# The attention takes over PSUM banks of the projections one at a time, and rotation and transposes move into its first rounds

### Which function is being tuned?

```python
px = modulate(rmsnorm(x, norm_mix[l]), m[:, :, 3], m[:, :, 4]) @ w_mix_in[l]
pc = modulate(rmsnorm(ctx, norm_mix[l]), mc[:, :, 3], mc[:, :, 4]) @ w_mix_in[l]
q, k, v, gb, gc, u = split_heads(px, q_norm[l], k_norm[l])
qc, kc, vc, gbc, gcc, uc = split_heads(pc, q_norm[l], k_norm[l])
a = latent_attention(apply_rope(q, cos, sin), apply_rope(k, cos, sin), v, kc, vc)
sc = gb * short_conv3(gc * u, conv_w[l])
mix = jnp.concatenate([rmsnorm(a, attn_out_norm[l]), rmsnorm(sc, conv_out_norm[l])], axis=-1)
x = x + m[:, :, 5] * (mix @ w_mix_out[l])
```

### What was edited?

The final rotation and the value transposes leave the list of the projections. The transposes now stand in the rounds 0 and 2 of the attention, the rotation of key unit 5 in round 3; all three use bank 6. The wait for all pairs ahead of the first score is gone: the attention's ring goes on with the three pairs other than pair 3, in the order that they have at that point, and each use waits for its bank's last user. Round 2 has two tiles and round 3 has four; in the rounds 5, 13, 21 and 29 the value matmuls stand between the first and the second tile and one tile stands behind the transposes. The two sets of temporaries of the head norms change places in memory, so that the second one lives on while the attention starts, and the raw values have a place in it.

```diff
@@ -248,7 +248,7 @@
             if ev[3] == 3 and i >= 1:
                 out.append(("ones", i - 1))
             out.append(ev)
-    return out + [("rot", 5), ("vturn",)]
+    return out
 
 
 def attention_order():
@@ -258,12 +258,19 @@
         if n + 1 < 32:
             out.append(("score", n + 1))
         h = n // 4 - 1
-        if n >= 4 and n % 4 < 3:
-            out.append(("value", h, n % 4))
+        values = [("value", h, n % 4)] if n >= 4 and n % 4 < 3 else []
         if 0 <= n < 32:
-            out += fills[3 * n:3 * n + 2]
-            out.append(("turn", n))
-            out += fills[3 * n + 2:3 * n + 3]
+
+            tiles = fills[3 * n - (n == 3):3 * n + 3 - (n == 2)]
+            if n == 0:
+                out += tiles[0:2] + [("vturn", 0)] + tiles[2:] + [("turn", n)]
+            elif n % 8 == 5:
+                out += tiles[0:1] + values + tiles[1:2] + [("turn", n)] + tiles[2:]
+            else:
+                out += {2: [("vturn", 1)], 3: [("rot", 5)]}.get(n, values)
+                out += tiles[0:2 + (n == 3)] + [("turn", n)] + tiles[2 + (n == 3):]
+        else:
+            out += values
         if n in (12, 20, 28):
             out.append(("square", "mixc", n // 8 - 1))
         elif n in (14, 22, 30):
@@ -609,10 +616,11 @@
         self.gate_c = mem.put("gc", [P, TX])
         self.cu = mem.put("cu", [P, TX + 2])
         t = Mem(nc, mem.at)
-        self.qk.append([t.put(f"m_u{i}", [P, T1]) for i in range(5)])
+        self.qk.insert(0, [t.put(f"m_u{i}", [P, T1]) for i in range(5)])
         self.PT = [mem.put(f"PT{i}", [P, 6, TX]) for i in range(2)]
         self.pr = [mem.put(f"pr{i}", [P, T1]) for i in range(2)]
         self.sx = mem.put("sx", [P, 4, 4])
+        self.vraw = self.qk[1][4]
         mem = Mem(nc, TOP - 3 * 4 * TX - 32)
         self.acc_c, self.acc_a, self.sq_m = (mem.put(n, [P, TX]) for n in ("acc_c", "acc_a", "sq_m"))
 
@@ -803,12 +811,13 @@
                 r.use(ev, s.q_v, ev[1] + 1)
             elif ev[0] == "rot":
                 r.use(ev, s.q_sin, ev[1] + 1)
-        r.use(("vturn", 0), s.v_out, 4)
-        r.use(("vturn", 1), s.v_out, 8)
         self.of.update(r.of)
-        self.rest_qkv = r.rest()
-
-        r, conv = Ring([0, 1, 2]), Ring([7])
+
+
+        last, r, conv = r.last, Ring([b for b in r.order if b != 3]), Ring([7])
+        r.last.update(last)
+        conv.last[7] = last[3]
+        self.of.update({("vturn", 0): (3, last[3]), ("vturn", 1): (3, (s.v_out, 4)), ("rot", 5): (3, (s.v_out, 8))})
         for ev in ATTENTION:
             if ev[0] == "score":
                 r.use(ev, s.exp, ev[1] + 1)
@@ -1164,6 +1173,12 @@
     ada_units(6, 1)
 
 
+    def rotated(ev):
+        i = ev[1]
+        out = pair(ps, bank_of(ev))
+        w.wait_ge(s.q_n, 4 * i + 4)
+        w.then_inc(e.matmul(out[:, 0:TX], t.c1("rot"), t.qk[i % 2][0][:, 0:TX], start=True, stop=True), s.q_rot)
+
     for ev in QKV:
         if ev[0] == "mm":
             i = ev[2]
@@ -1183,25 +1198,21 @@
             for c0, n in (COLSX if i < 4 else COLS1):
                 ins = e.matmul(out[:, c0:c0 + n], t.c1("ones64"), t.qk[i % 2][4][:, c0:c0 + n], start=True, stop=True)
             w.then_inc(ins, s.q_mm)
-        elif ev[0] == "rot":
-            i = ev[1]
+        else:
+            rotated(ev)
+
+
+    for ev in ATTENTION:
+        if ev[0] == "rot":
+            rotated(ev)
+        elif ev[0] == "vturn":
             out = pair(ps, bank_of(ev))
-            w.wait_ge(s.q_n, 4 * i + 4)
-            w.then_inc(e.matmul(out[:, 0:TX], t.c1("rot"), t.qk[i % 2][0][:, 0:TX], start=True, stop=True), s.q_rot)
-        else:
             w.wait_ge(s.v_raw, 1)
-            for half in range(2):
-                out = pair(ps, bank_of(("vturn", half)))
-                for i in range(3):
-                    blk = 3 * half + i
-                    ins = e.transpose(out[:, i * P:(i + 1) * P], t.pr[0][:, blk * P:(blk + 1) * P], cs("ident"))
-                w.then_inc(ins, s.v_turn)
-
-
-    for sem, value in B.rest_qkv:
-        w.wait_ge(sem, value)
-    for ev in ATTENTION:
-        if ev[0] == "score":
+            for i in range(3):
+                blk = 3 * ev[1] + i
+                ins = e.transpose(out[:, i * P:(i + 1) * P], t.vraw[:, blk * P:(blk + 1) * P], cs("ident"))
+            w.then_inc(ins, s.v_turn)
+        elif ev[0] == "score":
             n = ev[1]
             h, qb = divmod(n, 4)
             r0 = 64 * (h % 2)
@@ -1223,7 +1234,9 @@
             _, h, piece = ev
             w.wait_ge(s.pt, 8 * h + 8)
             w.wait_ge(s.v_out, 8)
-            if h % 2 == 0:
+            if h == 0:
+                w.wait_ge(s.q_sin, 6)
+            elif h % 2 == 0:
                 w.wait_ge(s.att, h // 2)
             for i in (2 * piece, 2 * piece + 1):
                 ins = e.matmul(ps[:, 6, :], t.vp[:, i, 2 * (h // 4) + h % 2, :], t.PT[h % 2][:, i, :],
@@ -1730,10 +1743,10 @@
             ada_row(7, k - 6)
 
 
-    for ev in QKV + [("mm", None, 7, 0)]:
+    for ev in QKV:
         if ev[0] == "mm" and ev[3] == 0:
             i = ev[2]
-            if 0 < i < 7:
+            if i:
                 j = i - 1
                 T, cols = (TX, COLSX) if j < 4 else (T1, COLS1)
                 m = split_of("w_mix_in", j)
@@ -1743,8 +1756,7 @@
                     w.wait_ge(s.q_out, j - 1)
                 w.copy(q[0][:, 0:T], halves(pair(ps, B.of["p", m][0]), cols), s.q_raw)
                 w.act(q[4][:, 0:T], q[0][:, 0:T], ACT.Square, s.q_sq)
-            if i < 7:
-                highs(split_of("w_mix_in", i) - 1, last)
+            highs(split_of("w_mix_in", i) - 1, last)
         elif ev[0] == "ones":
             i = ev[1]
             T = TX if i < 4 else T1
@@ -1752,17 +1764,15 @@
             w.wait_ge(s.q_mm, i + 1)
             w.act(q[2][:, 0:T], pair(ps, B.of[ev][0])[:, 0:T], ACT.Ln, s.q_ln, scale=1.0 / 64, bias=cs("eps", n=1))
             w.act(q[3][:, 0:T], q[2][:, 0:T], ACT.Exp, s.q_exp, scale=-0.5)
-        elif ev[0] == "vturn":
-            m = split_of("w_mix_in", 6)
-            w.wait_ge(s.product, DONE[m])
-            w.copy(t.pr[0][:], halves(pair(ps, B.of["p", m][0]), COLS1), s.v_raw)
+    m = split_of("w_mix_in", 6)
+    w.wait_ge(s.product, DONE[m])
+    w.copy(t.vraw[:], halves(pair(ps, B.of["p", m][0]), COLS1), s.v_raw)
 
 
     def attend(n):
         x = t.sx[:, n % 4, :]
         w.wait_ge(s.softmax, 4 * n + 2)
         w.wait_ge(s.turned, max(n - 1, 0))
-        w.wait_ge(s.v_turn, 2)
         w.act(t.pr[n % 2][:], pair(ps, B.of["score", n][0])[:, 0:T1], ACT.Exp, s.exp, bias=x[:, 1:2], scale=0.125,
               accum_out=x[:, 2:3])
 
@@ -2417,6 +2427,21 @@
     w.wait_ge(s.x_out, 16)
     w.wait_ge(s.product, end_of("w_out1_2", KT - 1))
     w.wait_ge(s.const1, 16)
+
+    def rotated(ev):
+        i = ev[1]
+        if i == 0:
+            ada(7)
+            scales(2, 7, "norm_ffn2")
+        raw, v, tt, y = (a[:] for a in t.qk[i % 2][0:4])
+        dst = t.qT[:, i, :] if i < 4 else t.kT[:, i - 4, :]
+        if i >= 4:
+            w.ts(dst[:, TX:T1], raw[:, TX:T1], 1.0, None, ALU.mult, None, s.q_out)
+        w.wait_ge(s.q_rot, i + 1)
+        w.tt(tt[:, 0:TX], pair(ps, B.of[ev][0])[:, 0:TX], t.c1("sin"), ALU.mult, s.q_sin)
+        w.wait_ge(s.q_cos, i + 1)
+        w.tt(dst[:, 0:TX], v[:, 0:TX], tt[:, 0:TX], ALU.add, s.q_out)
+
     for ev in QKV:
         if ev[0] == "ones":
             i = ev[1]
@@ -2430,27 +2455,7 @@
             w.stt(y, tt, 1.5, y, ALU.add, ALU.mult, s.q_n)
             w.stt(raw, raw, sm("q_norm" if i < 4 else "k_norm"), y, ALU.mult, ALU.mult, s.q_n)
         elif ev[0] == "rot":
-            i = ev[1]
-            if i == 0:
-                ada(7)
-                scales(2, 7, "norm_ffn2")
-            raw, v, tt, y = (a[:] for a in t.qk[i % 2][0:4])
-            dst = t.qT[:, i, :] if i < 4 else t.kT[:, i - 4, :]
-            if i >= 4:
-                w.ts(dst[:, TX:T1], raw[:, TX:T1], 1.0, None, ALU.mult, None, s.q_out)
-            w.wait_ge(s.q_rot, i + 1)
-            w.tt(tt[:, 0:TX], pair(ps, B.of[ev][0])[:, 0:TX], t.c1("sin"), ALU.mult, s.q_sin)
-            w.wait_ge(s.q_cos, i + 1)
-            w.tt(dst[:, 0:TX], v[:, 0:TX], tt[:, 0:TX], ALU.add, s.q_out)
-        elif ev[0] == "vturn":
-            w.wait_ge(s.zeros, 2)
-            for half in range(2):
-                w.wait_ge(s.v_turn, half + 1)
-                src = pair(ps, B.of["vturn", half][0])[:, 0:384].rearrange("p (a b) -> p a b", b=P)
-                for g in range(2):
-                    for par in range(2):
-                        w.ts(t.vp[:, 3 * half:3 * half + 3, 2 * g + par, 64 * par:64 * par + 64],
-                             src[:, :, 64 * g:64 * g + 64], 1.0, None, ALU.mult, None, s.v_out)
+            rotated(ev)
 
 
     def largest(n):
@@ -2466,6 +2471,16 @@
         w.own()
         w.then_inc(e.reciprocal(x[:, 3:4], x[:, 2:3]), s.softmax)
```

(16 more changed lines are left out.)

### What did one profiled run look like?

One profiled execution on the slowest core, in us unless ns is written; L12 is line 12 of the kernel. 1 busy time (PEld: TensorE's weight loads), 2 busy tenths in 40 slices (PEclk: granted clock), 3 DMA queues, 4 the chain that ended last, 5 costly groups with the idle time before them and its releaser, 6 DMA issues.

```text
span 2916.1 us, 37137 instructions
## 1 busy us (share of the span) xinstructions
PE 2818.2 (97%) x14501; PEld 2249.7 (77%) x14501; DVE 1474.7 (51%) x2070; ACT 1140.7 (39%) x1699; POOL 515.9 (18%) x299
## 2 busy tenths in 40 slices
PE   8999999998999999998999999998989999999999
PEld 4888888855556688887888888887867776788887
DVE  6634434365446733335755655554256664653443
ACT  4211212233444432223655555544365554432221
POOL 0000000013110100002443444434322223100000
PEclk9999999999999999999999999999999999999999
DMA  6423323142101423322211211111211112333232
GB/s 234 155 73 94 104 70 101 58 160 81 37 29 59 145 94 94 94 91 98 78 52 44 66 59 59 52 52 37 71 60 56 50 55 82 114 98 94 88 100 80
DMA packets 69872, 241.78 MB, mean 83 GB/s; under 512 B 8218, under 2 KB 8346, under 8 KB 69314
## 3 DMA queue, kind: packets, MB, share of 16 engines
q1 hardware_dynamic: 62032, 221.28, 23.7%
q10 hardware_dynamic: 7666, 18.13, 1.8%
HBM read 232.74 MB, written 6.64 MB: 82 GB/s over the span
## 4 chain that ended last, share of the span: by engine, by line
PE 85%; ACT 7%; DVE 5%; issue 1%; DMA 1%; POOL 0%; ACTq 0%; DVEq 0%; SPq 0%; POOLq 0%
PE ps L1049 59%; PE ps L1437 3%; PE ps L1242 2%; PE ps L1531 2%; PE ps L1211 2%; PE ps L1334 2%; PE ps L1374 2%; PE ps L1229 1%; ACT w_hi L442 1%; PE ps L1366 1%; PE ps L1079 1%; PE ps L1264 1%; PE ps L1508 1%; ACT r L442 1%; DVE f_t L460 1%
## 5 line engine op out<-in xcount | busy, mean ns | idle before, releaser
L1049 PE MATMUL ps<-Nh,w_hi 128*128 128x512 f32 (+1 forms) x1808 | 661.8, 366 | 14.7 <-DVE Nl L449 6.5
L1049 PE MATMUL ps<-Nl,w_hi 128*128 128x512 f32 (+1 forms) x1808 | 630.8, 349 | 0.0
L1049 PE MATMUL ps<-Nh,w_lo 128*128 128x512 f32 (+1 forms) x1808 | 628.5, 348 | 0.0
L442 ACT ACTIVATE w_hi<-w_raw 128x1024 fp32r<-128x1024 f32 (+1 forms) x352 | 368.1, 1046 | 633.9 <-PE ps L1049 524.8
L449 POOL TENSOR_TENSOR w_lo<-w_raw,w_hi 128x1024 fp32r<-128x1024 f32 x127 | 311.2, 2451 | 793.0 <-ACT w_hi L442 788.9
L1049 PEld LDWEIGHTS ps<-Nh,w_hi 128*128 128x128 f32 x1808 | 343.2, 190 | 85.7 <-issue 35.8
L449 DVE TENSOR_TENSOR w_lo<-w_raw,w_hi 128x1024 fp32r<-128x1024 f32 (+1 forms) x225 | 279.6, 1243 | 248.4 <-ACT w_hi L442 238.8
L1049 PEld LDWEIGHTS ps<-Nl,w_hi 128*128 128x128 f32 x1808 | 343.5, 190 | 50.8 <-issue 6.0
L1049 PEld LDWEIGHTS ps<-Nh,w_lo 128*128 128x128 f32 x1808 | 343.3, 190 | 44.0
L1049 PE MATMUL ps<-x1h,w_hi 128*128 128x512 f32 (+1 forms) x784 | 273.6, 349 | 3.3 <-DVE x1l L460 1.8
L1049 PE MATMUL ps<-x1l,w_hi 128*128 128x512 f32 (+1 forms) x784 | 266.5, 340 | 0.0
(11 more groups left out here) (337 smaller groups left out, 4746.8 us busy)
## 6 DMA issues: line engine op xcount, KB each, us to landing
w_raw<-in_w_in SPq DMA_DIRECT2D x132, 512.0 KB, 3.5
w_raw<-in_w_proj SPq DMA_DIRECT2D x89, 512.0 KB, 3.5
w_raw<-in_w_ada SPq DMA_DIRECT2D x52, 512.0 KB, 4.1
w_raw<-in_w_out SPq DMA_DIRECT2D x48, 448.0 KB, 3.3
w_raw<-in_w_out SPq DMA_DIRECT2D x24, 512.0 KB, 3.4
w_raw<-in_w_mix_in SPq DMA_DIRECT2D x19, 512.0 KB, 3.5
w_raw<-in_w_bdn SPq DMA_DIRECT2D x16, 512.0 KB, 3.5
w_raw<-in_w_mix_out SPq DMA_DIRECT2D x8, 512.0 KB, 3.6
```

Of the source, the lines that this page charges most:

```text
L442: self.then_inc(self.e.activation(out, in_, func, **kw), sem)
L1049: ins = e.matmul(out[:, 512 * j:512 * j + n], a[:, kk, :], x[:, kk, c0:c0 + n], start=k == 0 and p == 0, stop=k == nt - 1 and p == 2)
```

### What were the times without the change?

| what | value |
|---|---|
| median of 3 runs | 2915.65 us |
| profiled execution, its own time | 2917.9 us |
| its span in the trace | 2916.1 us |
| PE busy (share of the span) | 2818.2 us (97%) |
| DVE busy | 1474.7 us (51%) |
| ACT busy | 1140.7 us (39%) |
| POOL busy | 515.9 us (18%) |
| chain that ended last | PE 85%, ACT 7%, DVE 5%, issue 1%, DMA 1% |
| mean granted clock | 0.989 |

### Faster or slower?

Change in run time: -0.38%.

The changed kernel took 2905.23 us (median of 6 runs, 2899.03 to 2911.55) against 2916.86 us before (median of 6, 2915.04 to 2919.87): ratio 0.9962, with a 95% interval of 0.9948 to 0.9977. That is 11.6 us less by the medians, and 6.7 to 15.2 by the interval. A second set of runs of the same kernel gave 2903.88 against 2916.73 us, ratio 0.996 (0.9946 to 0.9973).

A forecast was written before the change was run, and what follows sets the result against it. TensorE was taken to set the time around the change and mostly later. From 2915.65 us, 9.6 for the attention's start and 3 for the bank 7 waits came off, giving 2903 us, range 2898 to 2910.5.

The forecast's parts named there:

- TensorE stands still ahead of the attention only because of its list's order: Last projection to first score: TensorE sets the time, idling only through its list's bad order, with waits of 1.80 and 4.43 us.
- The slow pace behind the wait is part of the gain, and comes off with the idle time: First scores, taking 5.45 us: the clock should not fall without idle time, so nearly all of the 9.6 us comes off.
- The start is worth 9.6 us: Last projection to first attention tile: 16.8 us hold about 7.2 us of work; nearly all the other 9.6 comes off.
- The first probabilities are divided about 3.5 us after the first score began, and TensorE gets there no earlier: Attention start: scores, tiles and value transposes fill about 3.5 us until the division; TensorE reaches the probabilities' transposes no earlier.
- VectorE has room for the moved copies and the rotation: First attention rounds: 1.6 us of value copies in each of two, then a rotation, against about 2 us slack in 4.4.
- The waits for bank 7, which the convolution's products take one after the other, are worth 3 us: Attention: moving value matmuls ahead of a new unit hides most of the 3.1 and 0.8 us waits, counted as 3 us.
- Everything later should simply start earlier: Everything after these places is mostly bound by TensorE and simply starts earlier; no further gain or loss in the sum.
- the two terms: The forecast's two gains: 9.6 us at the attention's start and 3 us from the waits for bank 7.
- The way to a slower kernel: First four rounds: VectorE work delays each division, four times 1.6 us wait and 3.7 slow pace, about 2924 us; slower: 0.03.

### Why was the prediction right, and which terms it sized too small?

The forecast was 2903 us in 2898 to 2910.5, faster by over 0.2%; the kernel took 2905.2 (ratio 0.9962, 0.9948 to 0.9977). The main cause of the gain is the order in which TensorE's list put the end of the projections: the last keys' rotation and the values' transposes, each with a VectorE chain before or behind it, stood ahead of a first score that needed neither. Moving them into the attention's rounds shortened the stretch from the last value projection to the last value product by 10.8 us when it was done without the new order of the tiles, of 15.5 us in all (202.1 to 186.6). The handing over of the bank pairs one by one is a small part of this: with a wait for all pairs put back ahead of the first score the stretch was 0.9 us longer.

- **TensorE stands still ahead of the attention only because of its list's order.** Held. Before it waited 1.80 us for the rotation and 4.43 us for the copies of the turned values; after the change the first score starts 0.21 us behind the start of the last projection matmul, with no wait in front.
- **The slow pace behind the wait is part of the gain, and comes off with the idle time.** Held in the stretch, and shown apart: with 17 unused matmuls put into the 4.43 us wait of the old kernel, the two scores took 2.8 us in place of 5.45 and the granted clock stayed at 1.0 where it had been 0.50. The level of 0.50 is 1.2 GHz and that of 1.0 is 2.4 GHz. The Trainium skill, "TensorE: Matmul & The Clock Gate", section "Part 1: The HAM clock gate (the "warmup" mystery)", names these two levels. The same section of the Trainium skill says that the number of slow matmuls at a kernel's start differs from run to run of the same kernel. The traces show the like in the middle of a kernel: the same 2.86 us wait behind the attention came with a clock of 0.50 in one execution of the changed kernel and left it at 1.0 in another.
- **The start is worth 9.6 us.** Sized too small: 10.8. The work in the old 16.8 us was summed from durations, 7.2 us, but matmuls overlap in the pipeline: the two scores, put at 3.1 us, are 2.77 us from their first start to that of the next matmul (720.55 to 723.32). By the distance of starts the new list is through its first transposes in 6.2 us, with one tile more and the rotation and three transposes less. Of the 10.8 us, 6.2 are the two old waits and 4.0 the slow pace (5.38 against 2.77 us for the scores, 2.73 against 1.48 for two tiles, 0.70 against 0.57 for the transposes); 0.6 are not assigned.
- **The first probabilities are divided about 3.5 us after the first score began, and TensorE gets there no earlier.** The outcome held, the number did not: 4.95 us (720.55 to 725.50), for one part because VectorE was in the last head norm until 722.38 and started on the first score only then. TensorE arrived 0.33 us later, so this was near to a new wait.
- **VectorE has room for the moved copies and the rotation.** Held: TensorE has no wait for divided probabilities in the stretch, and none in the changed kernel with the old order of the tiles either.
- **The waits for bank 7, which the convolution's products take one after the other, are worth 3 us.** Sized too small: the new order of the tiles alone in the old kernel shortened the stretch by 4.0 us, and the old order in the changed kernel lengthened it by 4.7. A wait named 0.78 us costs 0.95: the tile behind it began 1.18 us after the last matmul before it (904.58 to 905.76), where 0.23 us is the pace; five such waits make 4.75 us. In the whole time this term alone is not resolved (ratio 0.999, 0.9978 to 1.0002).
- **Everything later should simply start earlier.** Nearly: in the profiled execution 1.0 and 1.1 us of the 15.5 us are spent again in later parts. The 1.0 us is the clock, which fell to 0.50 at the wait behind the attention; in the six of eight profiled executions where it did so, the part up to the end of the second feed-forward took 438.2 or 438.3 us, in the two others 437.3 and 437.4. The gain is 12.6 us forecast, 11.6 measured by the medians, 13.2 in the profiled spans. Together the two terms were 2.9 us too small for the stretch (12.6 against 15.5), and the later loss was not in the sum, so that the end came this close is in part luck: the errors cancel.
- **The way to a slower kernel**, waits for the division in each of the first rounds with a slow pace behind each, did not happen. Its 2924 us is four times 5.3 us on top of the forecast of 2903, so it still counts the gain at the start, which its words ("on top of an unchanged start") leave unclear; without that gain it would be 2934.

One theory formed after the result fell: that the shorter of the two waits was a minor part. With only the rotation put back ahead of the first score, the stretch was 7.3 us longer than in the changed kernel (193.9 against 186.6), although the wait itself was 1.85 us. What stays open is how often such a short wait brings the lower clock: it did in that execution, and did not in three others with waits of 1.80, 1.81 and 1.91 us at the same place. The whole times do not settle it: with the rotation put back the kernel took 2907.65 us, with the wait for all pairs 2906.2. Open too is how much of a gain in the stretch reaches the whole time on average: filling the wait shortened the stretch by 3.4 us and left the whole time at a ratio of 1.0002 (0.9991 to 1.0013). The part from the second feed-forward to the last output projection took 1181.0 to 1191.9 us in eight profiled executions, with 47.6 to 68.6 us of it at a clock of 0.50, a spread that hides a term of 3 us.

### What carries over to other kernels?

Where one stage hands over to the next, ask for each instruction ahead of the new stage's first one whether that one needs it; what it doesn't need, and what has a long chain of another engine around it, belongs behind it, in slots where the matrix engine has other work. Price such a wait with the slow pace that may follow it, and read work from the distance of starts, not from durations. A gain of a few microseconds is best judged in the stretch that it acts on, since the rest of a long kernel can vary by more.

### What did the runs show of the hardware?

- The granted clock fell to 0.50 during an idle time of 4.43 and of 4.44 us in the two kernels that have it. Behind a wait of 1.85 us it fell as well in one execution, within the rotation that followed (1.00 from 722 to 723 us, 0.53 from 723 to 724), and behind waits of 1.80, 1.81 and 1.91 us it did not in three others. At a wait of 2.86 us it fell in six of eight executions, within the wait or up to 1.2 us behind it, and in one execution of the changed kernel but not in the other. The length of the wait alone does not tell what follows.
- In the kernel before the clock came back from 0.50 between 736 and 737 us, though TensorE had been busy again since 728.23.
- Matmuls that nothing reads, put into an idle time, kept the clock at 1.0 and brought the stretch 3.4 us down, but no gain in the whole time was found.
- The last part, from the last output projection to the end, took 372.2 or 372.3 us in all eight profiled executions; the variation between executions lies in earlier parts, most of it in the one before, where the time at a clock of 0.50 was 47.6 us in the fastest and 68.6 in the slowest.
